# The last heads of a sparse attention layer: one low part of the output weights made by GpSimd, the other by VectorE at the end, with copies, gatings and compressed products in another order

### What is the reference?

```python
def masked_softmax(logits, mask):
    logits = jnp.where(mask, logits.astype(jnp.float32), NEG_INF)
    m = jnp.max(logits, axis=-1, keepdims=True)
    e = jnp.exp(logits - m) * mask
    return e / jnp.maximum(jnp.sum(e, axis=-1, keepdims=True), 1e-30)

def nsa_layer(h, shared, rel_bias, in_w, out_w):     # 16 heads of 64, T = 256, D = 1024
    proj = h @ in_w
    z = proj[..., B_WIDTH:4 * B_WIDTH].reshape(Bn, T, N_BRANCH, B_HEADS, B_HEAD_DIM)
    gates = jax.nn.sigmoid(proj[..., 4 * B_WIDTH:].astype(jnp.float32)).reshape(Bn, T, N_BRANCH, B_HEADS)
    ...
        s_c = jnp.einsum('bghqd,bgcd->bghqc', qb, k_cmp).astype(jnp.float32) + dense_bias(d_c)
        p_c = masked_softmax(s_c, d_c >= 0)
        o_c = jnp.einsum('bghqc,bgcd->bghqd', p_c.astype(v_cmp.dtype), v_cmp)
    ...
    y = jnp.sum(gates[..., None].astype(o.dtype) * o * jax.nn.silu(z), axis=2)
    return y.reshape(Bn, T, B_WIDTH) @ out_w
```

### What was edited?

GpSimd makes the low part of block `wide` after the low part of query 14. VectorE makes that of block `wide + 1` after head 14's work. VectorE's copy of head 11 moves ahead of the gating of heads 8 and 9, and other gatings, the factors of heads 8 to 11 and the compressed gatings change places. ScalarE takes both copies of head 15 and its high part of `wide + 1` goes behind head 13's copy; its copy of the turned compressed weights moves up. The second compressed product moves from head 13 to head 14. GpSimd adds columns 0 to 511 of the compressed branch before it sums heads 8 to 11.

```diff
--- before.py
+++ after.py
@@ -744,19 +744,35 @@
             ch.settle()
             for h in range(8):
                 query_lo(h)
+            def first_out_lo():
+
+                pool.wait_ge(S["w_hi"], wide + 1)
+                pool.wait_ge(S["w_split"], wide)
+                pool.wait_ge(S["q_lo"], 15)
+                nc.gpsimd.tensor_tensor(split_tile(w_lo, wide)[:, :], raw_of(mm_raw[wide])[:, :],
+                                        split_tile(w_hi, wide)[:, :].bitcast(F32), ALU.subtract).then_inc(S["w_split"], 1)
+                pool.wait_ge(S["w_split"], wide + 1)
+
+            def add_columns(cs):
+
+                ch.settle()
+                for q in range(MT):
+                    pool.wait_ge(S["c_used"], q + 1)
+                    add_compressed(nc.gpsimd, q, cs).then_inc(S["y_parts"], 1)
+
             for j in range(3):
                 ch.settle()
                 for h in range(8 + 4 * j, min(12 + 4 * j, BH)):
                     query_lo(h)
+                    if h == 14:
+                        first_out_lo()
                 pool.wait_ge(S["q_lo"], min(12 + 4 * j, BH))
                 pool.wait_ge(S["fac"], j + 1)
                 pool.wait_ge(S["o_used"], 2 * j + 2)
                 branch_sum(nc.gpsimd, ch, j)
-            ch.settle()
-            for cs in (slice(0, 512), slice(512, 768)):
-                for q in range(MT):
-                    pool.wait_ge(S["c_used"], q + 1)
-                    add_compressed(nc.gpsimd, q, cs).then_inc(S["y_parts"], 1)
+                if j == 1:
+                    add_columns(slice(0, 512))
+            add_columns(slice(512, 768))
 
             for n in range(2):
                 cs = slice(n * 512, (n + 1) * 512)
@@ -1243,25 +1259,38 @@
             z_tanh(1)
             split_for(m + 1)
             head_exp(1)
-            for h in range(BH):
-                if h in Z_TILES:
-                    z_tanh(2 + Z_TILES.index(h))
+            def pT_copy(h, br):
+
                 act.wait_ge(S["p_tr"], h + 1)
                 if h >= 2:
                     act.wait_ge(S["o_head"], h - 1)
-                nc.scalar.activation(pT[h % 2][:, 0, :], TB[0][:, 0:384], ACT.Copy).then_inc(S["pT0"], 1)
-                if h in Z_SPLITS:
+                nc.scalar.activation(pT[h % 2][:, br, :], TB[br][:, 0:384], ACT.Copy).then_inc(S[("pT0", "pT1")[br]], 1)
+
+            for h in range(12):
+                if h in Z_TILES:
+                    z_tanh(2 + Z_TILES.index(h))
+                pT_copy(h, 0)
+                if h in Z_SPLITS[:-1]:
                     split_for(first_mm["b_z"] + 6 + Z_SPLITS.index(h))
+                if h == 11:
+                    act.wait_ge(S["c_tr"], 1)
+                    nc.scalar.activation(pcT, G[2][0:8 * NCMP, :], ACT.Copy).then_inc(S["c_trs"], 1)
                 if h + Q_SLOTS < BH:
                     query_hi(h + Q_SLOTS)
-                if h + 2 < BH:
+                if h + 2 < 13:
                     head_exp(h + 2)
                 if h == 9:
                     act.wait_ge(S["c_arg"], 1)
                     nc.scalar.activation(pc[:, :, :, :], pc[:, :, :, :], ACT.Exp).then_inc(S["c_exp"], 1)
-                if h == 11:
-                    act.wait_ge(S["c_tr"], 1)
-                    nc.scalar.activation(pcT, G[2][0:8 * NCMP, :], ACT.Copy).then_inc(S["c_trs"], 1)
+            pT_copy(12, 0)
+            head_exp(13)
+            head_exp(14)
+            pT_copy(13, 0)
+            split_hi(wide + 1)
+            pT_copy(14, 0)
+            head_exp(15)
+            pT_copy(15, 0)
+            pT_copy(15, 1)
             y1_hi(0)
             y1_hi(1)
             log_exp_tables()
@@ -2085,34 +2114,47 @@
             z_silu(1)
             scores(1)
             split_for(m + 1)
-            for h in range(BH):
+            def pT_copy(h):
+
                 dve.wait_ge(S["p_tr"], h + 1)
                 if h >= 2:
                     dve.wait_ge(S["o_head"], h - 1)
                 nc.vector.tensor_copy(pT[h % 2][:, 1, :], TB[1][:, 0:384]).then_inc(S["pT1"], 1)
+
+            for h in range(12):
+                pT_copy(h)
+                if h == 11:
+                    dve.wait_ge(S["z_out"], 6)
+                    gated_heads(4)
                 if h in Z_TILES:
                     z_silu(2 + Z_TILES.index(h))
                 if h + 2 < BH:
                     scores(h + 2)
                 if h == 10:
                     c_scale()
-                if h in Z_SPLITS:
+                if h in Z_SPLITS[:-2]:
                     split_for(first_mm["b_z"] + 6 + Z_SPLITS.index(h))
-                if h >= 2 and h % 2 == 0:
+                if h in (2, 4, 6, 8):
                     if h == 2:
                         dve.wait_ge(S["tm_out"], 4)
-                    if h == 10:
-                        dve.wait_ge(S["z_out"], 6)
                     gated_heads(h // 2 - 1)
                     if h % 4 == 0:
                         factors(h // 4 - 1)
                 if h == 9:
                     c_shift()
-                if h == 12:
-                    dve.wait_ge(S["z_out"], 8)
-                    c_gated(0)
-                if h == 13:
-                    c_gated(1)
+            pT_copy(12)
+            scores(14)
+            gated_heads(5)
+            pT_copy(13)
+            dve.wait_ge(S["z_out"], 8)
+            c_gated(0)
+            scores(15)
+            pT_copy(14)
+            c_gated(1)
+            factors(2)
+            gated_heads(6)
+            dve.wait_ge(S["w_split"], wide + 1)
+            split_lo(wide + 1)
             y1_lo(0)
             gated_heads(BH // 2 - 1)
             factors(3)
@@ -3115,8 +3157,8 @@
                     piece += 1
                 if h == 11:
                     c_weights_T()
-                if h in (12, 13):
-                    c_out(h - 12)
+                if h in (12, 14):
+                    c_out(h // 2 - 6)
                 if h == BH - 1:
                     pe.wait_ge(S["nmx"], BH)
                     y1_transposes(0)
```

### What does the profiler show before the change?

One profiled execution on the slowest core, in us unless ns is written; L12 is line 12 of the kernel. 1 busy time (PEld: TensorE's weight loads), 2 busy tenths in 40 slices (PEclk: granted clock), 3 DMA queues, 4 the chain that ended last, 5 costly groups with the idle time before them and its releaser, 6 DMA issues. The chain is left out here.

```text
span 1040.0 us, 18083 instructions
## 1 busy us (share of the span) xinstructions
PE 998.0 (96%) x7583; PEld 890.1 (86%) x7583; DVE 674.4 (65%) x973; ACT 613.4 (59%) x948; POOL 125.6 (12%) x119
## 2 busy tenths in 40 slices
PE   6999998989999999899999999999999999999997
PEld 5999887878998888789887999988889979899985
DVE  5788665757865687876566564555558976454544
ACT  6779686755565666465676644443457975444442
POOL 1010057540100122530000200000001100000000
PEclk9999999999999999899999999999999999999999
DMA  9885255543677432236343565555544455555541
GB/s 339 305 266 167 81 174 192 164 144 104 191 254 255 162 122 82 82 122 205 121 161 89 185 212 176 188 187 178 197 133 157 147 177 199 174 195 185 180 162 41
DMA packets 116480, 178.25 MB, mean 171 GB/s; under 512 B 5204, under 2 KB 74098, under 8 KB 116400
## 3 DMA queue, kind: packets, MB, share of 16 engines
q1 hardware_dynamic: 115136, 174.01, 50.7%
q0 software_dynamic: 1120, 2.97, 0.8%
q10 hardware_dynamic: 144, 0.13, 0.0%
HBM read 176.05 MB, written 1.05 MB: 170 GB/s over the span
## 5 line engine op out<-in xcount | busy, mean ns | idle before, releaser
L1514 DVE TENSOR_TENSOR sb_w_lo<-sb_raw,sb_w_hi 128x2048 fp32r<-128x2048 f32 (+1 forms) x139 | 309.5, 2227 | 197.3 <-ACT sb_w_hi L800 197.1
L800 ACT ACTIVATE sb_w_hi<-sb_raw 128x2048 fp32r<-128x2048 f32 (+1 forms) x134 | 254.2, 1900 | 134.7 <-PE G L2369 109.4
L2367 PE MATMUL X<-sb_hT_hi,sb_w_hi 128*128 128x256 f32 x784 | 222.9, 284 | 1.8 <-DVE sb_w_lo L1514 0.9
L2368 PE MATMUL X<-sb_hT_lo,sb_w_hi 128*128 128x256 f32 x784 | 221.3, 282 | 0.0
L2369 PE MATMUL X<-sb_hT_hi,sb_w_lo 128*128 128x256 f32 x784 | 221.2, 282 | 0.0
L2367 PEld LDWEIGHTS X<-sb_hT_hi,sb_w_hi 128*128 128x128 f32 x784 | 149.4, 191 | 3.6 <-DVE sb_xp L2266 1.1
L2368 PEld LDWEIGHTS X<-sb_hT_lo,sb_w_hi 128*128 128x128 f32 x784 | 149.4, 191 | 0.7
L2369 PEld LDWEIGHTS X<-sb_hT_hi,sb_w_lo 128*128 128x128 f32 x784 | 149.4, 191 | 0.0
L2367 PE MATMUL G<-sb_w_hi,sb_uT_hi 128*128 128x512 f32 x304 | 120.7, 397 | 0.9 <-DVE sb_uT_lo L2302 0.5
L2369 PE MATMUL G<-sb_w_hi,sb_uT_lo 128*128 128x512 f32 x304 | 120.1, 395 | 0.0
L2368 PE MATMUL G<-sb_w_lo,sb_uT_hi 128*128 128x512 f32 x304 | 120.0, 395 | 0.0
(11 more groups left out here) (536 smaller groups left out, 1882.9 us busy)
## 6 DMA issues: line engine op xcount, KB each, us to landing
sb_raw<-in_mlp_w SPq DMA_DIRECT2D x64, 1024.0 KB, 5.2
sb_raw<-in_ada_w SPq DMA_DIRECT2D x22, 1024.0 KB, 5.4
sb_raw<-in_b_in_w SPq DMA_DIRECT2D x16, 1024.0 KB, 5.5
sb_raw<-in_a_in_w SPq DMA_DIRECT2D x14, 1024.0 KB, 6.7
sb_raw<-in_sb_w_qkv SPq DMA_DIRECT2D x12, 1024.0 KB, 5.2
sb_raw<-in_rg_w_in SPq DMA_DIRECT2D x8, 1024.0 KB, 5.3
sb_raw<-in_a_out_w SPq DMA_DIRECT2D x4, 1024.0 KB, 5.2
sb_raw<-in_b_out_w SPq DMA_DIRECT2D x4, 1024.0 KB, 5.2
```

Source lines behind the costliest of these rows:

```text
L800: nc.scalar.activation(split_tile(w_hi, m)[:, 0:nk * w], raw_of(b)[:, 0:nk * w], ACT.Copy).then_inc(S["w_hi"], 1)
L1514: ins = nc.vector.tensor_tensor(split_tile(w_lo, m)[:, at], raw_of(b)[:, at], split_tile(w_hi, m)[:, at].bitcast(F32), ALU.subtract)
L2367: dt32(out, lh, rh, start=first, stop=False, skip_group_check=shared)
L2368: dt32(out, lh, rl, start=False, stop=False, skip_group_check=shared)
```

### How long did it take before?

| | |
|---|---|
| median of 3 runs | 1042.91 us (1041.36 to 1042.98) |
| the profiled execution, its own time | 1041.95 us |
| its span | 1040.0 us |
| mean granted clock of TensorE | 0.993 |
| busy: TensorE | 998.0 us (96%) |
| busy: VectorE | 674.4 us (65%) |
| busy: ScalarE | 613.4 us (59%) |
| busy: GpSimd | 125.6 us (12%) |
| TensorE's waits between 340 and 440 us, by releaser | 3.3 us VectorE `pT`, 0.7 us ScalarE `pT`, 0.5 us VectorE `vbd`, 0.4 us VectorE `pc` |

### Faster or slower?

The edit cost 0.61% of the run time.

The changed kernel takes 1047.82 us (median of 6 runs, 1046.93 to 1049.7). The kernel before takes 1042.13 us (median of 6 runs, 1039.05 to 1044.03). The ratio is 1.0061, with a 95% interval of 1.0042 to 1.0080: it is slower by 0.6%. The profiled execution took 1048.44 us.

The account below looks back on a forecast made before the run. The prediction took TensorE to bound this stretch. Head 12 later by 2.5 us plus 2 us before the output projection gave +4.5 us, all on the path: 1047.4 us, range 1041.5 to 1051.5.

Parts of the forecast that it names:

- the two places of the loss: Head 12, reached about 2.5 us later, and the stretch before the output projection, about 2 us more.
- one term was 1.2 us too large: At heads 11 and 12: TensorE reaches head 12 about 2.5 us later than before.
- That the hold comes from the running instruction: At the compressed weights' scaling: VectorE's product of 413.78 us waits for GpSimd's instruction until 418.2 us.
- The length of GpSimd's instruction: Behind query 14's low part: one 128x2048 split lasts 4.8 us, from 413.4 to 418.2 us.
- TensorE's idle time at head 11 and head 12's start: At head 11: TensorE idles about 4 us, falls to the lower clock, and reaches head 12 about 2.5 us later.
- The late split ahead of the output projection: Before the output projection: VectorE's late split, sharing with GpSimd's sums, adds about 2 us.
- The term that was missing: Before the output projection: about 2 us added, with no low clock priced there; only head 11's wait had one.
- What the new order is worth: Around head 11: saves about 2.6 + 3.4 us, less about 2 at the end; about 1039 us if VectorE isn't held; faster 0.2.

### Why was the prediction right, and which of its terms missed?

The forecast was 1047.4 us, slower by 4.5 us with a chance of 0.74, and the kernel took 1047.82 us beside 1042.13: slower by 5.7 us, or 0.6%. The direction and the two places of the loss were right. The closeness of the number is in part luck: one term was 1.2 us too large, one of 2.6 us was missing, and the kernel before had been taken at 1042.91 us. "The stage" is the stretch of a trace from TensorE's first product of the queries to its first scores of the next attention layer: 150.3 us before, 156.6 us after.

**Main cause.** GpSimd's low part of the first output block is a single instruction of 128x2048, and VectorE's operations on two inputs in SBUF, and its copies and scalings from SBUF to SBUF, don't run beside it. A product of 128x32 in the chain of the compressed weights took 4.28 us instead of 0.19. With this split given back to VectorE alone, the kernel took 1042.52 us, level with the kernel before; with the same work left to GpSimd but cut into four instructions, it took 1042.28 us.

**The second part of the loss** is VectorE's split of the second output block, which the change put ahead of the low part that the output projection needs. The two parts add up like this. The kernel before already had a wait of 2.60 us at head 11 and 6.8 us of low clock behind it, neither of which is left when both splits are made by VectorE among the heads and only the new order stays. In the changed kernel GpSimd's instruction keeps both up (3.69 us and 6.8 us), and the late split adds a second wait and a second low stretch. The late split alone, without GpSimd's instruction, leaves the kernel level with the one before; GpSimd's instruction alone, with the second split early, took 1044.89 us, slower by 0.36%.

**That the hold comes from the running instruction.** The prediction read this from a VectorE operation that ended at 420.51 us beside a pair of GpSimd's that ended at 420.48. The trace after shows it again (418.40 us against GpSimd's 418.35), and so does the kernel in which GpSimd starts behind the scaling: there a negation of 128x4 took 1.86 us and ended at 419.98 us, GpSimd's instruction at 419.95. Cutting the instruction into four let VectorE go on after about one piece, so it is neither the sum of GpSimd's work nor a shared bandwidth. The Trainium skill, "SBUF — State Buffer", section "Who interferes with whom", states that VectorE with two SBUF inputs contends with a GpSimd instruction that reads SBUF, that VectorE in a two-port mode contends with GpSimd too, and that whoever issues first has the shared ports for the whole instruction while the other is blocked. The rows named here agree: 4.28 us instead of 0.19, and 1.86 instead of 0.17.

**The length of GpSimd's instruction**, estimated at 4.8 us from 1.28 us for 128x512, was 4.52 us. The Trainium skill, "GPSIMD Engine Reference", section "Performance versus the Vector engine", gives 4497 ns for a float32 add of 2048 elements; the trace agrees, with 4.52 us for a subtraction of that size.

**TensorE's idle time at head 11 and head 12's start.** The prediction said a wait of about 4 us, the low clock all the same, and head 12 later by 2.5 us. The wait was 3.69 us, the low stretch 6.8 us as before. Measured from the start of the stage, head 12's transposes came at 84.1 us instead of 82.8: 1.3 us later. This step failed in its size. The chain of the compressed weights came when the prediction said (its transposes at 419.15 us, head 11's copy at 419.01, forecast near 419.2; the stage itself began 0.4 us later in this trace), but TensorE had stood still in the kernel before as well: the wait grew only from 2.60 to 3.69 us, and head 11's products began 1.2 us later, counted from the start of the stage.

**The late split ahead of the output projection.** The prediction gave it 2 us. The output projection started 3.7 us later than before (103.4 against 99.7 us from the start of the stage), so 2.4 us were added here, with a wait of 2.69 us. Size and place were right. With this split moved back among the heads, and GpSimd's instruction left as it was, that wait was gone, one of 0.7 us came up at the transposes of the projection's second half, and the kernel took 1044.89 us.

**The term that was missing** is the clock at that second wait. It stood at 0.50 from 440.3 to 447.1 us, 5.6 us of it with TensorE at work, at half speed: 2.6 us more between the start of the output projection and the next layer's first scores (53.2 us against 50.6). The forecast had priced the low clock of the first wait and not that of the second. The sum 1.3 + 2.4 + 2.6 = 6.3 us is what the stage lost, against 4.5 forecast. The size of this term is not fixed: behind the same wait of 2.7 us the low stretch lasted 6.8 us in the changed kernel and with GpSimd's instruction behind the scaling, but 3.4 us with the first split back on VectorE and with four pieces. What decides between the two is not shown. The Trainium skill, "TensorE: Matmul & The Clock Gate", section "What's actually happening", has 1.2 GHz as the level after idle time and 2.4 GHz after sustained work; both waits show the first, and the recovery at 447.1 us the second.

**What the new order is worth.** The prediction expected 2.6 + 3.4 us less, and 2 us back for the late split, if GpSimd did not hold VectorE up, a time of about 1039 us. With GpSimd out of the way and the late split in its new place the kernel took 1042.52 us: the old wait and its low clock went, but the late split's wait of 2.7 us, 3.4 us of low clock and a new wait of 0.9 us for head 12's copy took their place. With neither split at its new place, the stage was 2.0 us shorter than before, since VectorE's two splits then make TensorE wait 1.8 and 0.9 us; the ratio of 0.9994 (0.9979 to 1.0009) shows no gain. From there the late split alone adds 2.4 us to the stage, GpSimd's instruction alone 3.7 us, and both together 8.3 us, more than their sum. Two parts of the excess show in the rows. With the late split alone the low stretch at the second wait lasted 3.4 us, and with both it lasted 6.8 us, which is about 1.0 us. And with neither, TensorE waits 1.8 us for the copy behind VectorE's second split, but only 0.3 us with GpSimd's instruction and that split early, so "GpSimd's instruction alone" is priced too low by this.

### What carries over to other kernels?

Before an operation goes to GpSimd, list which operations of VectorE fall into its time and read two inputs from SBUF, or copy or scale from SBUF to SBUF: the smallest of them can wait for nearly the whole of it, and if it stands in a chain that TensorE needs, the engine that looked idle costs more than it relieves. If it must go there, cut it into short instructions. And price every new wait of TensorE together with the low clock that comes with it: here the wait of 2.7 us brought 2.6 us of lost speed in the changed kernel, and in two other traces, where the low stretch was half as long, about 1.7 us (an estimate, half of 3.4 us).

### What did the runs show of the hardware that was not expected?

- Cut into four, GpSimd's work took 5.62 us instead of 4.52, and VectorE got its turn between the pieces each time: its two products lasted 1.04 and 1.77 us instead of 0.19 and 0.66.
- Low stretches of the clock had two lengths in these traces, 6.8 us and 3.4 us, and the longer wait did not always bring the longer one. It was 6.8 us behind the first wait in the kernel before (2.60 us) and in every kernel with the wait of 3.69 us; 3.4 us behind the wait of 1.9 us with GpSimd behind the scaling, and behind the wait of 2.61 us with the late split behind the low part; and either of the two around the same second wait of 2.69 us. Waits of 1.8 us, with both splits back, and of 1.6 us, with four pieces, brought none.
- Four copies of 128x4 from SBUF to SBUF took 1.46 us instead of 0.38 beside one of GpSimd's sums of 128x512 (435.42 us in the changed kernel, ending as GpSimd's does at 436.84): being small did not exempt an operation. The same copies with GpSimd idle, in the kernel before:

```profile
438.43 0.38 DVE L2020 COPY sb_sums<-sb_esum 128x4 f32<-128x4 f32 x4
```

- Not every operation from SBUF to SBUF was held. A reciprocal of 128x16 took its usual 0.25 us in the middle of one of GpSimd's sums, while the product of two inputs behind it took 0.31 us instead of 0.18. In the changed kernel:

```profile
443.27 1.45 POOL L628 TENSOR_TENSOR sb_xn<-sb_xn,sb_sz 128x256 f32<-128x256 f32 x2
...
443.47 0.25 DVE L2051 RECIPROCAL sb_fac<-sb_sums 128x16 f32<-128x16 f32 x1
443.76 0.31 DVE L2052 TENSOR_TENSOR sb_fac<-sb_fac,sb_gsig 128x16 f32<-128x16 f32 x1
```
